# The last expert pass: down weights in eight quarter transfers, read-back behind the third quarter

## The chip, the cores and the metric

One core of a Trainium2 chip runs the whole step. The metric is the time of one execution on the device in microseconds (us). All times are offsets from the first instruction of the profiled execution unless they are durations.

## What is computed

One layer of a hybrid decoder runs for 520 tokens (512 of a prompt, 8 single-token samples) with D = 1024. The first two thirds of the time go to mixing branches, and none of that is touched. What the change touches is the mixture of experts at the end, and the sum that follows it. In the reference, cut to that:

```
combine = one_hot(group) * top-2 weights            # 32 experts, 2 per token
for gi in range(4):                                 # 4 groups of 8 experts
    gate = einsum('td,edf->tef', t, w_gate[gi])     # D 1024 -> 512
    up   = einsum('td,edf->tef', t, w_up[gi])
    act  = silu(gate) * up * combine[:, gi, :, None]
    y    = y + einsum('tef,efd->td', act, w_down[gi])   # 512 -> 1024
x = x + y ;  y_out = rmsnorm(x, norm_final)
```

## The kernel before, in words

The experts are taken two at a time, in 16 passes ("pairs", `NPAIR`). Each pass handles 64 token slots of either expert, so 128 rows. A pass on TensorE is `experts(n)` (L1104): 32 gate matmuls from `e_gate`, 32 up matmuls from `e_up` (both through the helper `two`, whose matmuls carry line L1095), the gathering of the next pass's tokens (L1066), a transpose of the activations (L1137), and 32 down matmuls from `e_down[0]` and `e_down[1]`. (The counts are records of the profile.) The down matmuls accumulate over four row blocks `f` of the down weights into two column halves `hf`. Before the change they run in the order: row blocks 0 and 1 for both halves, then row blocks 2 and 3 for both halves. Semaphore `y_mm` counts the finished halves. ScalarE (L1847) and VectorE (L2606) then scale each half into `y_sb`, and GpSimd (`store_pass`, L2016) scatters `y_sb` to rows of `y_rows` in HBM.

The last pass (`last_of` set) gathers nothing. Its result stays in `y_sb[1]` and is not stored. In place of the gathers, TensorE makes a one-hot matrix `oh_t` (L1120) and brings the residual rows of the first two of five token tiles into PSUM (`own(0)`, `own(1)`, L1101).

All weights are loaded by SyncE (SP) in `load_pair` (L632 on) through one queue: `e_gate` (4 MB by its shape), `e_up` (4 MB), and `e_down[0]`, `e_down[1]` (2 MB each; L649, L650). There is one buffer of each, so a load waits until the pass before has finished with it: the gate load for `gate_mm`, the up load for `gu_mm`, the down loads for `y_mm`. Passes 0 and 1 have issue code of their own (`load_pair(0)`, `load_second`). A loop issues passes 2 to 15.

Behind the loop SP waits until the last store has landed (`y_free`, counted up by GpSimd at L2013), and issues five reads of `y_rows` into `yt` (L805). Each takes 104 tokens with two rows of 4 KB, 832 KB in all. The final stage runs over these five token tiles. GpSimd adds the two rows of each token for tiles 0 and 1 (L2050), VectorE for tiles 2 to 4 (L2628). TensorE turns the sum into PSUM (`turned_sum`, L1454), adds the last pass's rows by the one-hot matrix (`last_rows`, L1464), and sums squares (L1475, L1479). ScalarE makes the root, VectorE scales (L2634), and SP stores each tile of the output (L809). `turned_sum(0)` stands right behind the last down matmuls on TensorE, and it waits for GpSimd's add of tile 0.

```
sp.wait_ge(y_free, rounds * NPAIR + 1)
for t in range(NT):
    sp.dma_start(yt[:, t, :, :], y_rows...[t]).then_inc(yt_loaded[t], 16)
```

Of the kernel before, what the change touches and what calls it, by code (L numbers as in the profile page):

```python
# [37 lines left out]
NE = NG * EPG  # L38
DE = 512
# [3 lines left out]
NPAIR = NE // 2  # L43
# [230 lines left out]
def build_step(nc, a, o):  # L274

    ctx = ExitStack()
    with ctx:
        def sem(name):
            return ctx.enter_context(nc.semaphore(name))
# [138 lines left out]
        y_sb = [place(f"y_sb{i}", [128, D], "RA", i * D) for i in range(2)]  # L418
# [21 lines left out]
        e_gate = place("e_gate", [128, 2, KD, DE], "HT")  # L440
        e_up = place("e_up", [128, 2, KD, DE], "RAW")
        e_down = [place("e_down0", [128, DE // 128, D], "CQ"), place("e_down1", [128, DE // 128, D], "RAW", 8192)]
# [29 lines left out]
        fill = moe_buf("fill", [128, 16])  # L472
# [12 lines left out]
        act_t = moe_z("act_t", [128, DE // 128, 128])  # L485
# [12 lines left out]
        pp = [ctx.enter_context(nc.psum_tensor(f"pp{i}", [128, 2, 512], F32)) for i in range(4)]  # L498
# [22 lines left out]
        ring_loaded = [sem(f"ring_loaded{i}") for i in range(4)]  # L521
# [18 lines left out]
        zeroed, st_zeroed = sem("zeroed"), sem("st_zeroed")  # L540
# [11 lines left out]
        h_consts, rstd_parts, pair_ready = sem("h_consts"), sem("rstd_parts"), sem("pair_ready")  # L552
        gain_ready = sem("gain_ready")
        oh_mm, oh_ready = sem("oh_mm"), sem("oh_ready")
        y_blank, no_rows, y_zero = sem("y_blank"), sem("no_rows"), sem("y_zero")
        lg_ready, lg_exp, hit_ready, rank_mm, rounds_set = (sem(n) for n in (
            "lg_ready", "lg_exp", "hit_ready", "rank_mm", "rounds_set"))
        eg_loaded, eu_loaded = sem("eg_loaded"), sem("eu_loaded")
        ed_loaded = [sem(f"ed_loaded{i}") for i in range(2)]
        sel_ready, rows_mm, rows_ready = sem("sel_ready"), sem("rows_mm"), sem("rows_ready")  # L560
        gather_mm, xt_ready = sem("gather_mm"), sem("xt_ready")
        gate_mm, gu_mm, silu_done, act_ready = (sem(n) for n in ("gate_mm", "up_mm", "silu_done", "act_ready"))
        at_mm, at_out, y_mm = sem("act_turned_mm"), sem("act_turned_out"), sem("y_mm")
        y_act, y_dve = sem("y_left_half"), sem("y_right_half")
        y_stored, y_free = sem("y_stored"), sem("y_free")
        row_step = sem("row_step")
        half_mm = sem("half_mm")
        eg_rest, ed_rest = raw_loaded[0], raw_loaded[1]
        eg_rest_in, ed_rest_in = (16 * len(range(i, NBLK, 3)) for i in range(2))
        yt_loaded = [sem(f"yt_loaded{i}") for i in range(NT)]  # L570
# [26 lines left out]
        def _(sp):  # L597
# [32 lines left out]
            def pair(w, e, n):  # L630
                return a[w][bass.ds(e, n)].rearrange("o p (k n) -> p o k n", o=n, n=DE if w != "w_down" else D)

            def load_pair(e, used=None):

                if used is not None:
                    sp.wait_ge(gate_mm, used)
                    sp.dma_start(e_gate[:], pair("w_gate", e, 2)).then_inc(eg_loaded, 16)
                    sp.wait_ge(gu_mm, used)
                else:
                    sp.wait_ge(tile_mm, 2 * NBLK)  # L640
                sp.dma_start(e_up[:], pair("w_up", e, 2)).then_inc(eu_loaded, 16)
                if used is not None:
                    sp.wait_ge(y_mm, 2 * used)
                else:
                    sp.wait_ge(router_mm, 1)
                    sp.dma_start(e_gate[:], pair("w_gate", e, 2)).then_inc(eg_loaded, 16)
                    mmed(sp, ("f_norm",))
                    mmed(sp, ("sd_outer", NH - 1))
                sp.dma_start(e_down[0][:], pair("w_down", e, 1)[:, 0]).then_inc(ed_loaded[0], 16)  # L649
                sp.dma_start(e_down[1][:], pair("w_down", e + 1, 1)[:, 0]).then_inc(ed_loaded[1], 16)  # L650

            def load_second():

# [36 lines left out]
            for ev in SCHEDULE:  # L690
# [37 lines left out]
                elif e in ("s_score", "s_value"):  # L728
                    n = ev[1] + (NS if e == "s_value" else 0)
                    if n + 4 < 2 * NS:  # L730
                        load_kv(n + 4)
                elif e == "kk":
                    n = ev[1]
# [57 lines left out]
            load_pair(0)  # L791
            load_second()

            with sp.Fori(2, NPAIR) as p:
                load_pair(p * 2, p)

            sp.wait_ge(rounds_set, 1)
            rounds = sp.value_load(n_rounds[0:1, 0:1], min_val=1, max_val=9)
            with sp.If(rounds > 1):
                with sp.Fori(1, rounds) as r:  # L800
                    with sp.Fori(0, NPAIR) as p:
                        load_pair(p * 2, r * NPAIR + p)
            sp.wait_ge(y_free, rounds * NPAIR + 1)
            for t in range(NT):
                sp.dma_start(yt[:, t, :, :], y_rows.rearrange("(t p c) n -> t p c n", c=2, t=NT)[t])\  # L805
                    .then_inc(yt_loaded[t], 16)
# [13 lines left out]
        def _(pe):  # L820
# [283 lines left out]
            def experts(n, first_of=None, last_of=None):  # L1104
# [39 lines left out]
                pe.wait_ge(at_out, n + 1)  # L1144
                pe.wait_ge(y_act, n + 1)
                pe.wait_ge(y_dve, n + 1)
                for i in range(2):
                    pe.wait_ge(ed_loaded[i], (n + 1) * 16)
                if first_of is None:
                    pe.wait_ge(ed_rest, ed_rest_in + 32)  # L1150
                nf = DE // 256
                for fh in range(2):
                    for hf in range(2):
                        cs = slice(hf * 512, (hf + 1) * 512)
# [735 lines left out]
        def _(pool):  # L1890
# [3 lines left out]
            for ev in SCHEDULE:  # L1894
# [112 lines left out]
                elif e == "moe":  # L2007
# [22 lines left out]
                    pool.wait_ge(y_zero, ROWS_ZEROED)  # L2030
                    for i in range(4):
                        pool.wait_ge(out_s0[i], 32)
                    nc.gpsimd.memset(fill[:, 3:4], 0.0).then_inc(y_blank, 1)
                    nc.gpsimd.memset(y_sb[1][:], 0.0).then_inc(y_blank, 1)
                    pool.wait_ge(y_blank, 2)
                    nc.gpsimd.memset(fill[:, 1:2], 0.0).then_inc(y_free, 1)
                    pool.wait_ge(no_rows, 1)
                    with pool.Fori(0, rounds) as r:
# [682 lines left out]
```

## Time and profile before

| | us |
|---|---|
| median of 3 runs (lowest, highest) | 1384.88 (1384.71, 1386.62) |
| span of the profiled execution, first to last instruction | 1385.7 |
| TensorE busy with matmuls | 1295.6 |
| VectorE, ScalarE, GpSimd busy | 485.1, 451.6, 141.1 |

The page gives no time of its own for the profiled execution beside its span. The span lies inside the three runs, 0.8 us over their median, so it stands for a usual run. A line of the timeline tells start, duration, engine, source line, operation, tiles and count. In brackets it tells how long the engine sat idle before it and what ended that. A line of the chain of waits tells what the end of the program hung on at each moment.

### The profile page before, as it was taken

The page shows a single profiled execution, that of the slowest core. Times are in us where ns is not written, and L with a number is a line of the kernel's source. Part 1 is how long each engine was busy: PE and PEld are TensorE (multiplying, and loading weights), DVE is VectorE, ACT ScalarE, POOL GpSimd, SP SyncE. Part 2 cuts the span into 40 slices and gives each one's busy share as a digit, 9 for nine tenths or more (in the row PEclk, how much of TensorE's full clock was granted, in tenths as well). Part 3 has the DMA queues.
Part 4 walks back from the last instruction along what each step waited for, and adds up shares of the span by engine and source line. Part 5 has one row for each costly group of instructions (what it writes and reads, how often), then busy time and mean ns, then how long its engine had stood idle before and what let it go on. Part 6 is the DMA issues. An engine that isn't in the chain of part 4 may idle for free.

```text
span 1385.7 us, 24097 instructions
## 1 busy us (share of the span) xinstructions
PE 1295.6 (93%) x10407; PEld 1011.1 (73%) x10407; DVE 485.1 (35%) x882; ACT 451.6 (33%) x775; POOL 141.1 (10%) x208
## 2 busy tenths in 40 slices
PE   3999999899999998989999899999999999999997
PEld 3999988688999998779999888544454444454435
DVE  6332243433346556742344876210010100010003
ACT  5532223443234466344447664101111111011012
POOL 2320000000122211100111112010000000000010
PEclk9999999999999999989999999999999999999999
DMA  5235327533162133432113347899999999999983
GB/s 213 74 108 163 116 94 316 212 140 120 64 222 92 61 100 100 132 100 84 54 39 112 151 154 321 329 401 429 429 431 431 431 431 428 429 431 431 429 284 83
DMA packets 67152, 317.69 MB, mean 229 GB/s; under 512 B 29987, under 2 KB 38563, under 8 KB 44277
## 3 DMA queue, kind: packets, MB, share of 16 engines
q1 hardware_dynamic: 64765, 312.54, 57.8%
q0 software_dynamic: 2304, 3.94, 0.7%
q8 instruction: 65, 1.06, 0.3%
q14 instruction: 18, 0.15, 0.0%
HBM read 295.80 MB, written 25.10 MB: 232 GB/s over the span
## 4 chain that ended last, share of the span: by engine, by line
PE 66%; DMA 20%; DVE 6%; ACT 5%; issue 2%; SPq 0%; POOL 0%; DVEq 0%; ACTq 0%
PE pp L900 34%; DMA e_up<-in_w_up 17%; PE pp L1095 14%; PE pp L1066 2%; PE pp L950 2%; DMA e_down<-in_w_down 1%; DVE w_l L2069 1%; PE pp L1269 1%; PE pp L1289 1%; DMA raw<-in_w_blk 1%; PE pp L1297 1%; ACT w_h L1510 1%; PE pp L1202 1%; PE pp L1454 1%; PE pp L1464 1%
## 5 line engine op out<-in xcount | busy, mean ns | idle before, releaser
L900 PE MATMUL pp<-ht_h,w_h 128*128 128x260 f32 x1280 | 270.6, 293 | 9.1 <-DVE ht_l L2188 9.1
L900 PE MATMUL pp<-ht_h,w_l 128*128 128x260 f32 x1280 | 260.4, 285 | 0.0
L900 PE MATMUL pp<-ht_l,w_h 128*128 128x260 f32 x1280 | 260.4, 285 | 0.0
L900 PEld LDWEIGHTS pp<-ht_h,w_h 128*128 128x128 f32 x1280 | 200.6, 192 | 14.6 <-issue 14.0
L900 PEld LDWEIGHTS pp<-ht_l,w_h 128*128 128x128 f32 x1280 | 200.5, 192 | 0.0
L900 PEld LDWEIGHTS pp<-ht_h,w_l 128*128 128x128 f32 x1280 | 200.1, 191 | 0.0
L2069 DVE TENSOR_TENSOR w_l<-raw,w_h 128x2048 fp32r<-128x2048 f32 x52 | 120.8, 2324 | 103.6 <-ACT w_h L1510 103.5
L1095 PE MATMUL pp<-e_up,xt 128*64 128x512 f32 x512 | 116.6, 609 | 18.1 <-DMA e_up<-in_w_up 18.1
L1095 PE MATMUL pp<-e_down,act_t 128*64 128x512 f32 x512 | 115.1, 602 | 3.3 <-DMA e_down<-in_w_down 3.3
L1510 ACT ACTIVATE w_h<-raw 128x2048 fp32r<-128x2048 f32 x52 | 99.5, 1914 | 56.7 <-PE pp L900 53.1
L1095 PE MATMUL pp<-e_gate,xt 128*64 128x512 f32 x512 | 112.6, 592 | 1.2 <-ACT xt L1830 1.2
L1095 PEld LDWEIGHTS pp<-e_up,xt 128*64 128x64 f32 x512 | 36.3, 140 | 96.1 <-issue 67.7
L1066 PE MATMUL pp<-sel,h2p 104*128 104x128 bf16 x1800 | 105.4, 219 | 0.0
L1066 PEld LDWEIGHTS pp<-sel,h2p 104*128 104x128 bf16 x1800 | 101.9, 98 | 0.2
L1095 PEld LDWEIGHTS pp<-e_gate,xt 128*64 128x64 f32 x512 | 36.8, 137 | 73.8 <-issue 73.5
L1095 PEld LDWEIGHTS pp<-e_down,act_t 128*64 128x64 f32 x512 | 36.3, 138 | 70.2 <-issue 68.7
L2594 DVE SCALAR_TENSOR_TENSOR act_r<-pp,slot_r,sg 128x512 f32<-128x512 f32 x16 | 12.0, 751 | 213.2 <-PE pp L1095 213.2
L2606 DVE TENSOR_SCALAR y_sb<-pp,slot_w 128x512 f32<-128x512 f32 x16 | 12.0, 751 | 202.7 <-PE pp L1095 202.7
L2135 DVE SCALAR_TENSOR_TENSOR cacc<-xpad,params,cacc 128x512 f32<-128x512 f32 x72 | 62.1, 863 | 56.2 <-ACT cacc L1566 54.5
L1842 ACT ACTIVATE act_t<-pp 128x512 f32<-128x512 f32 x16 | 9.6, 597 | 199.7 <-PE pp L1137 199.7
L2013 POOL TENSOR_TENSOR fill<-fill 128x1 f32<-128x1 f32 x47 | 16.3, 353 | 435.8 <-DVE y_sb L2606 273.3
L1563 ACT ACTIVATE xpad<-pp 128x520 f32<-128x520 f32 x24 | 14.5, 605 | 77.5 <-PE pp L900 77.4
(451 smaller groups left out, 1685.8 us busy)
## 6 DMA issues: line engine op xcount, KB each, us to landing
e_up<-in_w_up SPq DMA_DIRECT2D x16, 4096.0 KB, 22.6
e_gate<-in_w_gate SPq DMA_DIRECT2D x15, 4096.0 KB, 20.8
e_down<-in_w_down SPq DMA_DIRECT2D x30, 2048.0 KB, 15.6
raw<-in_w_blk SPq DMA_DIRECT2D x52, 1024.0 KB, 5.1
kv_ring<-in_cache_k SPq DMA_DIRECT2D x8, 1024.0 KB, 5.6
kv_ring<-in_cache_v SPq DMA_DIRECT2D x8, 1024.0 KB, 4.8
s_ring<-in_state_gdn SPq DMA_DIRECT2D x16, 512.0 KB, 5.3
y_rows<-zero_y SPq DMA_DIRECT2D x10, 416.0 KB
```

The source lines that it names most:

```text
L900: last = mm(dst, w_[:, k, cs], x_[:, k, ts], start=(k == 0 and q == 0), stop=(k == KD - 1 and q == 2))
L950: last = mm(out[:, u, :], lhs(u), rhs(u), start=True, stop=True)
L1066: last = mm(pp[0][:, k // 4, (k % 4) * 128:(k % 4 + 1) * 128], src[:, t, k * 128:(k + 1) * 128], sel[:, t, :, :], start=(i == 0), stop=(i ...
L1095: last = mm(out[rows], lhs[:, rows], w, start=start, stop=stop, skip_group_check=True)
L1202: last = mm(ob[:, c, :], av_tok[:, c, g * 128:(g + 1) * 128], ws_t[:, g, :], start=False, stop=(c == NCH - 1))
L1269: last = mm(dst, qc[:, 2 * h + dc, c * CH:(c + 1) * CH], mk[:, 2 * h + dc, :], start=(dc == 0), stop=(dc == 1))
L1289: last = mm(side[:, dc, :], mv[:, mt, cc:cc + 128], prob_t[:, mt, :], start=(mt == 0), stop=(mt == 1))
L1510: fn(w_h[b % 2][:], raw[b % 3][:], ACT.Copy).then_inc(hi_ready, 1)
L1563: fn(whole(xpad[t % 2][:, 3:3 + T]), ps, ACT.Copy).then_inc(conv_copy, 1)
L2013: return tt(fill[:, 4 + i:5 + i], fill[:, 3:4], fill[:, 3:4], ALU.mult)
L2069: tt(w_l[b % 3][:], raw[b % 3][:], w_h[b % 2][:].bitcast(F32), ALU.subtract).then_inc(lo_ready, 1)
L2135: ins = stt(c_[:, 0:SEQ], x_[:, tap:tap + SEQ], param("w_conv", 4 * SLOT[t] + tap), c_[:, 0:SEQ], ALU.mult, ALU.add)
```

## The change

The loads of the last pass come from a new function, `load_last`. Its gate and up loads are as before. Its down weights go out as eight transfers of 512 KB, ordered by row block (quarter) `f`, with both experts of a quarter beside each other. Quarters 0 to 2 count on `ring_loaded[0..2]` (semaphores that the earlier stages are done with, at 128), quarter 3 on `ed_loaded`. In the last pass TensorE waits for each quarter by itself and takes the row blocks outermost: for each `f`, both column halves. When the matmuls of the third quarter (`f` = 2) are done it counts `last_quarter` up, and SP waits for that, beside `y_free`, ahead of the five reads of `y_rows`. The semaphore `y_blank` goes, and GpSimd uses `zeroed` (at 3 by then) in its place.

```diff
-        y_blank, no_rows, y_zero = sem("y_blank"), sem("no_rows"), sem("y_zero")
+        no_rows, y_zero = sem("no_rows"), sem("y_zero")
...
+        quarter_loaded, quarter_in = ring_loaded, 128
+        last_quarter = sem("last_quarter")
...
+            def load_last(used):
+
+                sp.wait_ge(gate_mm, used)
+                sp.dma_start(e_gate[:], pair("w_gate", NE - 2, 2)).then_inc(eg_loaded, 16)
+                sp.wait_ge(gu_mm, used)
+                sp.dma_start(e_up[:], pair("w_up", NE - 2, 2)).then_inc(eu_loaded, 16)
+                sp.wait_ge(y_mm, 2 * used)
+                for f in range(DE // 128):
+                    for i in range(2):
+                        sp.dma_start(e_down[i][:, f], pair("w_down", NE - 2 + i, 1)[:, 0, f])\
+                            .then_inc(quarter_loaded[f] if f < DE // 128 - 1 else ed_loaded[i], 16)
...
-            with sp.Fori(2, NPAIR) as p:
+            with sp.Fori(2, NPAIR - 1) as p:
                 load_pair(p * 2, p)
+            load_last(NPAIR - 1)
...
-                    with sp.Fori(0, NPAIR) as p:
+                    with sp.Fori(0, NPAIR - 1) as p:
                         load_pair(p * 2, r * NPAIR + p)
+                    load_last(r * NPAIR + (NPAIR - 1))
             sp.wait_ge(y_free, rounds * NPAIR + 1)
+            sp.wait_ge(last_quarter, rounds)
             for t in range(NT):
...
                 pe.wait_ge(y_act, n + 1)
                 pe.wait_ge(y_dve, n + 1)
+                nf = DE // 256
+                if last_of is not None:
+                    for f in range(2 * nf):
+                        if f < 2 * nf - 1:
+                            pe.wait_ge(quarter_loaded[f], quarter_in + (last_of + 1) * 32)
+                        else:
+                            for i in range(2):
+                                pe.wait_ge(ed_loaded[i], (n + 1) * 16)
+                        for hf in range(2):
+                            cs = slice(hf * 512, (hf + 1) * 512)
+                            last = two(pp[2][:, hf, :], act_t[:, f, :], e_down[0][:, f, cs], e_down[1][:, f, cs],
+                                       f == 0, f == 2 * nf - 1)
+                            if f == 2 * nf - 1:
+                                last.then_inc(y_mm, 1)
+                        if f == nf - 1:
+                            last.then_inc(half_mm, 1)
+                        if f == 2 * nf - 2:
+                            last.then_inc(last_quarter, 1)
+                    return
                 for i in range(2):
                     pe.wait_ge(ed_loaded[i], (n + 1) * 16)
...
-                    nc.gpsimd.memset(fill[:, 3:4], 0.0).then_inc(y_blank, 1)
-                    nc.gpsimd.memset(y_sb[1][:], 0.0).then_inc(y_blank, 1)
-                    pool.wait_ge(y_blank, 2)
+                    nc.gpsimd.memset(fill[:, 3:4], 0.0).then_inc(zeroed, 1)
+                    nc.gpsimd.memset(y_sb[1][:], 0.0).then_inc(zeroed, 1)
+                    pool.wait_ge(zeroed, 5)
```

## Rows read from the trace of the kernel before

**Rows 1.** The page's second part: the span in 40 slices, clock and transfer rate.
```profile
PEclk9999999999999999989999999999999999999999
...
GB/s 213 74 108 163 116 94 316 212 140 120 64 222 92 61 100 100 132 100 84 54 39 112 151 154 321 329 401 429 429 431 431 431 431 428 429 431 431 429 284 83
```

**Rows 2.** The chain of waits, 1200 to 1386 us: start, duration, what.
```profile
1242.39 22.64 DMA e_up<-in_w_up
...
1272.20 23.39 DMA e_up<-in_w_up
...
1318.85 0.02 issue
...
1319.41 20.10 DMA e_down<-in_w_down
...
1339.75 8.78 PE pp L1095 x32
1348.54 1.96 PE pp L1454 x16
...
1352.28 1.79 PE pp L1454 x16
```

**Rows 3.** The timeline: pass 13's down, pass 14's up matmuls, then the last pass's end.
```profile
1279.47 7.09 PE L1095 MATMUL pp<-e_down,act_t 128*64 128x512 f32 x32
...
1295.64 8.78 PE L1095 MATMUL pp<-e_up,xt 128*64 128x512 f32 x32 [2.22 <-DMA e_up<-in_w_up]
...
1334.91 1.56 PE L1101 MATMUL pp<-x,consts 128*128 128x416 f32 x4
1335.11 0.60 ACT L1842 ACTIVATE act_t<-pp 128x512 f32<-128x512 f32 x1 [8.07 <-PE pp L1137]
...
1339.75 8.78 PE L1095 MATMUL pp<-e_down,act_t 128*64 128x512 f32 x32 [3.28 <-DMA e_down<-in_w_down]
```

**Rows 4.** The timeline: last loads, the read-back, and the adds that wait for it.
```profile
1318.86 0.35 SPq L649 DMA_DIRECT2D e_down<-in_w_down  x1
...
1319.41 0.34 SPq L650 DMA_DIRECT2D e_down<-in_w_down  x1
...
1331.31 0.18 POOL L2013 TENSOR_TENSOR fill<-fill 128x1 f32<-128x1 f32 x1 [9.85 <-DMA y_rows<-y_sb,rows_of]
1331.52 2.31 SPq L805 DMA_DIRECT2D yt<-y_rows  x5
...
1343.63 2.35 POOL L2050 TENSOR_TENSOR yt<-yt 104x1024 f32<-104x1024 f32 x1 [12.14 <-DMA yt<-y_rows]
...
1347.81 2.35 POOL L2050 TENSOR_TENSOR yt<-yt 104x1024 f32<-104x1024 f32 x1 [1.84 <-DMA yt<-y_rows]
...
1351.89 1.22 DVE L2628 TENSOR_TENSOR yt<-yt 104x1024 f32<-104x1024 f32 x1 [2.56 <-DMA yt<-y_rows]
```

**Rows 5.** Stretches of 2 us: five engines' busy time, then clock, DMA share, GB/s.
```profile
1296.00:1298.00 2.00, 2.00 (x8) 0.54 (x6) 0.00 (x0) 0.00 (x0) 0.00 (x0) 0.66 1.02 430
1298.00:1300.00 2.00, 2.00 (x8) 0.60 (x6) 0.00 (x0) 0.00 (x0) 0.38 (x2) 0.50 0.94 401
...
1340.00:1342.00 2.00, 2.00 (x9) 0.69 (x7) 0.00 (x0) 0.00 (x0) 0.00 (x0) 0.75 0.81 193
1342.00:1344.00 2.00, 2.00 (x8) 0.85 (x6) 0.00 (x0) 0.00 (x0) 0.37 (x1) 0.50 0.86 209
1344.00:1346.00 2.00, 2.00 (x10) 0.69 (x8) 0.00 (x0) 0.00 (x0) 1.98 (x1) 0.89 0.82 197
1346.00:1348.00 2.00, 2.00 (x12) 0.69 (x8) 0.00 (x0) 1.13 (x2) 0.19 (x1) 1.00 0.79 193
...
1350.00:1352.00 2.00, 2.00 (x20) 2.00 (x19) 0.11 (x1) 0.00 (x0) 0.16 (x1) 1.00 0.85 213
```

**Rows 6.** DMA issues by line: count, KB each, median us to landing.
```profile
e_down<-in_w_down SPq DMA_DIRECT2D x30, 2048.0 KB, 15.6
...
t_lo<-inv_rows SPq DMA_DIRECT2D x16, 32.0 KB, 1.8
```

More of the change, by code:

```diff
@@ L1150, in experts @@
                     pe.wait_ge(ed_rest, ed_rest_in + 32)
-                nf = DE // 256
                 for fh in range(2):
```

## The prediction

> **What bounds the kernel now.** I read the page's slices first. From the 27th to the 38th of the 40 slices the transfers run at 401 to 431 GB/s almost without a break, and in the last two the rate falls to 284 and 83 [rows 1]: the expert passes are bound by their weight stream, and the end of the program is not. The change lies where the one state goes over into the other, so I read that place in the chain of waits. Until 1319 us it alternates between a weight transfer and the matmuls that waited for it. Then come the last down weights, issued at 1319.41 and landed 20.10 us later, their 32 matmuls from 1339.75, and from 1348.54 the final stage on TensorE [rows 2]. The reader should see that everything behind 1348.54 hangs together on TensorE, so what the change is worth is the shift of that start, plus what the next tiles lose or gain.
>
> The timeline tells what else could end last there. TensorE is through with `own(1)` at 1334.91 + 1.56 = 1336.47, and the turned activations are there at 1335.71. It then sat idle 3.28 us for the down weights, and the 32 matmuls took 8.78 us where pass 13 had 7.09 [rows 3]. The difference, 1.69 us, is the clock: full up to about 1340, then 0.75 and 0.50 of 2.4 GHz (0.50 is 1.2 GHz) in the stretches behind the idle time, and full again from 1346. Pass 14's up matmuls at 1295.64, also 8.78 us, show the same behind an idle time of 2.22 us, with 0.66 and 0.50 [rows 3, 5]. A second path runs beside it. The read-back was issued at 1331.52, its first tile reached GpSimd at 1343.63, and the add of 2.35 us was done at 1345.98 [rows 4], 2.6 us before TensorE wanted it. **So the weights end last by only 2.6 us, and the read-back stands right behind them.** That slack is the number that the change has to be weighed against.
>
> **The change part by part.**
>
> *The gate and up loads* of the last pass are the same instructions behind the same waits. Straight code in place of a loop turn costs nothing as long as the stream has work queued, and it has over 10 us of it: a down transfer of 2048 KB waits a median of 15.6 us to land [rows 6], against 4.9 us for its bytes at 430 GB/s.
>
> *Eight issues instead of two.* SP spends 0.55 us on one (1318.86 to 1319.41) [rows 4], so the eight are out at 1318.86 + 8 x 0.55 = 1323.3. The stream gets to them later. The last two up loads on the chain landed at 1265.03 and 1295.59, and were issued 29.8 us apart [rows 2], so the last one is to land at about 1325.4 to 1326.2. Cost 0, covered by the up load; without that cover it would be 3.3 us.
>
> *When the quarters land.* Down weights are a third of a pass's 12 MB, so 9.9 to 10.2 us of stream. They would be complete at about 1335.3 to 1336.4, with quarters some 2.5 us apart, the third at 1333 to 1334. Before, the last came at 1339.5, and from 1331.5 on the read-back shared the engines. Smaller pieces could be slower, and no row shows 512 KB pieces of this tensor alone. One end is the stream's rate; the other is the read-back's 193 to 213 GB/s [rows 5], which makes each quarter 4.9 to 5.4 us and puts the third at 1340 to 1342.5. I take the stream's rate, the nearest row, as it is the same tensor on the same queue.
>
> *The down matmuls.* The word "as it lands" does not come true: TensorE is not free before 1336.47, when all or all but the last quarter are there. It starts at once, without the idle time and so at full clock: 7.09 us, ending at 1343.56 instead of 1348.54. That is 4.98 us won on TensorE. Three more semaphore waits, already met, cost no more than 0.02 us each (the issue piece at 1318.85) [rows 2]. Order `f` outermost keeps the 32 matmuls. The left half of the result is finished later than before in relation to the right one, but both scalings then run in time in which TensorE waits (next point).
>
> *The read-back.* This is the moved step. SP now holds five reads until the third quarter's matmuls are done: 1336.47 + 3/4 x 7.09 = 1341.79, issue at 1341.8. Before it was 1331.52. So the reads go out **10.3 us later**. Behind the wait on SP stand only these reads and the output stores, which wait for the final stage in any case. But GpSimd, VectorE and, through them, TensorE wait for the reads.
>
> How long does the first take? Tiles 0, 1 and 2 landed 4.18 and 4.08 us apart (1343.63, 1347.81, 1351.89, each ending an idle time on this transfer) [rows 4], and from 1340 to 1352, with the down weights all in, the transfers made only 193 to 213 GB/s at a DMA share of 0.79 to 0.86 [rows 5]: 832 KB in 4.13 us is 206 GB/s, so that is the read's own rate and not the weights' fault. The fixed part comes from one of the smallest transfers, 32 KB in 1.8 us [rows 6]. Together 5.9 us. Lower end: 1.8 us and the bytes at 431 GB/s, 3.8 us. Upper end: the 12.1 us of before, part of which went by behind the down weights, which are in now. I take 5.9, since the 4.13 us were seen twice with nothing else in flight. Tile 0 lands at 1347.75, its add ends at 1350.1, and TensorE starts the final stage at about **1350.2, against 1348.54: 1.65 us later**. Of the 4.98 us won, nothing is left.
>
> *The clock.* TensorE is idle from 1343.56 to 1350.2, 6.6 us, longer than the two idle times (2.2 and 3.28 us) that were each followed by half clock worth 1.69 us. I take 1.69 us for it. Lower end 0 (the stretch could pass within the idle time), upper end twice that, 3.4 us. Before, this price was paid inside the down matmuls and stands in the 4.98.
>
> *The next tiles.* `turned_sum(1)` began 3.74 us after `turned_sum(0)` (1352.28) [rows 2]. Now it is 1350.2 + 3.74 + 1.69 = 1355.6. Its own tile lands at 1347.75 + 4.13 = 1351.9 and is added by 1354.3, so it isn't late; without the clock's price it would be the later one, and the shift 2.0 us. Tiles 2 to 4 land at 1356, 1360 and 1364, ahead of TensorE's turn for them, which moves back with the rest. The semaphores renamed on GpSimd cost nothing: the same two memsets and one wait stand ahead of the first pass's store.
>
> **Sum**: -4.98 (down matmuls without idle time and half clock) + 6.64 (waiting for the first read and its add) + 1.69 (half clock in the final stage) = **+3.35 us** on the span of 1385.7. The span is 0.8 us over the median; set against the median of 1384.88 the forecast is **1388.2 us**.
>
> The Trainium skill (DMA: Bandwidth & Descriptors, section Rules for kernel authors) asks for at least 1 MiB per transfer, so it speaks against quarters of 512 KB. By an estimate from that page's fit (section Anatomy of one DMA: 2.0 us plus bytes at 436 GB/s), and if nothing overlapped, six pieces would take 19 us, the third quarter would land at about 1345 and the sum would be some 5 us larger. The rows speak against taking it so: transfers queued behind each other on this queue ran at 429 to 431 GB/s for most of the passes [rows 1].
>
> **Rivals.**
>
> *Read-back at full rate (not slower).* The reads are slow in the trace only because they followed close on other transfers; alone and behind a drained queue the first runs at the stream's 431 GB/s. Then tile 0 lands at 1341.8 + 3.8 = 1345.6, its add ends at 1347.95 and TensorE starts at 1348.0: -0.5 us with the clock kept, +1.2 with half clock, so 1384.4 to 1386.1, no change that can be told. It decides from a first read of under 5.4 us on: landed before 1347.2, the shift with half clock stays under 2.8 us. Against it: 193 to 213 GB/s from 1340 on, when nothing else was in flight [rows 5]. Chance 0.10. The same fit of the Trainium skill's DMA page gives this read 4.0 us, which would be this rival; the spacing of 4.1 us between landings, without any fixed part, disagrees with it.
>
> *Clock kept.* The reads are as slow as forecast, but the half clock passes while TensorE is idle, when it costs nothing: +2.0 us, 1386.9. Against it: both longer idle times in the passes were paid for afterwards. Chance 0.06.
>
> *Small pieces are slow.* Quarters come at the 193 GB/s end, the third at 1342.5, its matmuls end at 1344.3 and not at 1341.8, all reads are 2.5 us later, and the sum is +5.9, 1390.8. It decides from a third quarter landing after 1340.0 on. For it: no down transfer is cut so small in this trace. Chance 0.05.
>
> *A faster end.* Even with the clock kept, 2.8 us less would need the final stage to start at 1345.7 and the first read to land by 1343.3, 1.5 us after its issue, under the 1.8 us of a transfer of 32 KB [rows 6]. No row allows it; 0.05 is left for a shift of the weight stream that I don't see.
>
> **How the numbers follow.** A measurement here can tell about 0.2%, 2.8 us. The forecast has 0.74. Of that about 0.14 lies under +2.8 us, as a first read that is 0.55 us shorter, or a half clock that partly passes in the idle time, is enough. Slower: 0.60 + 0.05 = 0.65. Same: 0.14 + 0.10 + 0.06 = 0.30. Faster: 0.05. The range takes in the full-rate rival below (1384.4) and, above, the double clock price with half a microsecond more of latency (3.35 + 1.69 + 0.55 = +5.6, 1390.5); most of the slow pieces lies outside it, and so does the upper end of the first read.
>
> **What would show it.** Right: no idle time before the last 32 down matmuls, these at about 7.1 us; SP's five reads 5.3 us behind their start; GpSimd's first add about 6 us behind that; TensorE idle over 5 us before L1454 with that read as releaser, then clock 0.5. Wrong: the first read landing within 4 us, down matmuls that wait for a quarter, or a final stage that starts before 1348.5.

## The result, and the profile after

The changed kernel took **1391.47 us** in the median (1389.13 to 1393.90, 4 runs), beside 1384.80 us (1382.91 to 1386.62, 4 runs) for the kernel before: a ratio of 1.0046, 95% interval 1.0024 to 1.0068, or 6.67 us more. A second set of runs of the same kernel, on another chip, gave 1.0071 [1.0053, 1.0089]. So the change costs time, as forecast, but more of it: 1391.47 lies above the range's upper end of 1390.5.

The profiled execution after has a span of 1387.3 us and a time of 1389.13. That is only 1.6 us over the span of before, and it would mislead to stop there: `own(1)` ended at 1332.27 in it and at 1336.47 in the one of before, so the stretch ahead of the change happened to be 4.2 us shorter. (In other runs with the changed last pass that point lies anywhere up to 1339.18, in `e11_rows128_held`.) All comparisons of profiles below therefore count from the end of the last pass's `own(1)`, where the two kernels part.

The page's second part, clock and transfer rate in 40 slices, after (compare [rows 1]):

```profile
PEclk9999999999999999989999999999999999999989
...
GB/s 212 77 106 163 115 116 304 219 124 121 64 219 92 61 99 99 132 99 84 55 39 139 126 182 362 321 413 430 430 431 431 432 422 430 431 430 431 417 191 109
```

The weight stream holds its rate to slice 38 in both (417 here, 429 before). Slice 39, which has the stretch of the change in it, is slower (191 against 284), and the clock has a dip there that before doesn't show. Such slices are 35 us wide, so the readings below come from finer views.

The chain of waits after, 1325 to 1390 us (start, duration, what; compare [rows 2]):

```profile
1330.88 1.40 PE pp L1118 x4
1332.27 5.33 PE pp L1112 x24
...
1337.66 7.10 DMA yt<-y_rows
...
1344.83 2.35 POOL yt L2085
...
1347.22 3.74 PE pp L1489 x16
1350.97 2.92 PE pp L1499 x16
1353.89 1.79 PE pp L1489 x16
```

Where the 20 us of `e_down` stood, the chain now runs through three quarters of the down matmuls, a read of 7.10 us and GpSimd's add. The down weights are off it, and the read-back is on it.

The timeline after (start, duration, engine, line; in brackets the idle time before and its releaser; compare [rows 3, 4]):

```profile
1313.93 4.29 SPq L663 DMA_DIRECT2D e_down<-in_w_down  x8
...
1332.20 7.09 PE L1112 MATMUL pp<-e_down,act_t 128*64 128x512 f32 x32
1337.66 2.43 SPq L822 DMA_DIRECT2D yt<-y_rows  x5
1344.83 2.34 POOL L2085 TENSOR_TENSOR yt<-yt 104x1024 f32<-104x1024 f32 x1 [20.38 <-DMA yt<-y_rows]
1347.22 3.74 PE L1489 MATMUL pp<-consts,yt 104*128 104x104 f32 x16 [7.93 <-POOL yt L2085]
1349.33 2.36 POOL L2085 TENSOR_TENSOR yt<-yt 104x1024 f32<-104x1024 f32 x1 [2.16 <-DMA yt<-y_rows]
...
1353.84 1.22 DVE L2663 TENSOR_TENSOR yt<-yt 104x1024 f32<-104x1024 f32 x1 [13.75 <-DMA yt<-y_rows]
```

The down matmuls have no idle time in front and take 7.09 us: the idle time and the half clock of [rows 3] are gone. Then TensorE stands still for 7.93 us until the first add. The reads land at 1344.83, 1349.33 and 1353.84, that is 4.50 and 4.51 us apart.

Stretches of 2 us after (columns as in [rows 5]):

```profile
1340.00:1342.00 2.00, 0.00 (x0) 0.00 (x0) 0.09 (x1) 0.47 (x1) 0.00 (x0) 1.00 0.87 209
1342.00:1344.00 2.00, 0.00 (x0) 0.00 (x0) 0.00 (x0) 0.00 (x0) 0.00 (x0) 0.75 0.81 180
1344.00:1346.00 2.00, 0.00 (x0) 0.00 (x0) 0.00 (x0) 0.00 (x0) 1.17 (x1) 0.50 0.86 193
...
1350.00:1352.00 2.00, 2.00 (x11) 2.00 (x11) 0.00 (x0) 0.00 (x0) 1.69 (x1) 0.50 0.90 205
1352.00:1354.00 2.00, 2.00 (x15) 2.00 (x14) 0.16 (x1) 0.07 (x1) 0.00 (x0) 0.69 0.74 172
1354.00:1356.00 2.00, 2.00 (x21) 2.00 (x20) 1.07 (x1) 0.79 (x1) 0.00 (x0) 1.00 0.89 205
```

The reads make 180 to 209 GB/s although nothing but the five of them is in flight. The clock falls to 0.50 (1.2 GHz) while TensorE is idle and is whole again only after 1353: 10.2 us of half clock, 6.0 us of them behind TensorE's restart at 1347.22, where before had 3.4 us.

Counted from the end of `own(1)`, the final stage's first matmul starts after 14.95 us (before: 12.0), the second tile's after 21.5 (before: 15.7), and the last vector instruction ends after 51.2 (before: 45.4). The three steps add up: 2.95 us more at the first tile, 2.85 more up to the second, and hardly anything behind it. **5.8 us** in the profiles, against a forecast of 3.35.

### The profile page after: what moved, and what is told of

Same layout as the page of the kernel before. It is cut to its first block, busy times and chain, and to the rows that moved or that the text cites. A ratio compares the mean times of both kernels' runs of the same rounds, so it can differ in the third digit from the quotient of the medians.

```text
span 1387.3 us, 24095 instructions
## 1 busy us (share of the span) xinstructions
PE 1292.2 (93%) x10407; PEld 1007.1 (73%) x10407; DVE 485.0 (35%) x882; ACT 451.5 (33%) x775; POOL 141.5 (10%) x208
## 4 chain that ended last, share of the span: by engine, by line
PE 66%; DMA 19%; DVE 7%; ACT 5%; issue 2%; SPq 0%; POOL 0%; DVEq 0%; ACTq 0%
PE pp L917 33%; DMA e_up<-in_w_up 17%; PE pp L1112 14%; PE pp L1083 2%; PE pp L967 2%; DVE w_l L2104 1%; PE pp L1304 1%; PE pp L1324 1%; DMA raw<-in_w_blk 1%; PE pp L1332 1%; ACT w_h L1545 1%; PE pp L1489 1%; PE pp L1499 1%; PE pp L1012 1%; PE pp L1237 1%
```

## The experiments

One theory and its rivals were put to the chip. The theory is the one of the prediction: the hold on SP puts the slow reads on the path, and half clock comes on top. The rivals are: that the quarters or the new order of the down matmuls cost something themselves; that the slow reads are due to where the stored rows lie, or to the state in which the hold leaves the queue; and that the execution profiled before was not a usual one. Each median stands beside the runs of the kernel before on the same chip. The distances are from profiles, counted from the end of `own(1)` as above.

**The hold alone, taken out and put in.** `e1_no_hold`:

```diff
-            sp.wait_ge(last_quarter, rounds)
```

> The changed kernel without SP's wait for the third quarter; the eight quarter transfers and the row-block order stay. Theory A (the held read-back is the whole loss): the five reads go out when the last store has landed, 5 to 8 us before TensorE is through with own(1); the first tile is added some 9.5 to 10 us after that point, and the final stage starts there, where the kernel before needed 12.07 us: 2.2 to 2.5 us faster than before with the clock kept, 0.5 to 0.8 us faster with half clock behind an idle time of some 2.5 us; 1382.3 to 1384.3 us against 1384.8. Rival B (half of the loss comes from the eight transfers or from code ahead of the last pass): still 2 to 4 us slower than before, 1387 to 1389 us.

Measured: 1387.32 us, ratio 1.0016 [1.0002, 1.0031]. The chain of waits, then two lines of the timeline:

```profile
1327.70 17.44 DMA yt<-y_rows
1345.21 2.35 POOL yt L2084
1347.60 2.54 PE pp L1488 x16
...
1336.80 7.09 PE L1111 MATMUL pp<-e_down,act_t 128*64 128x512 f32 x32
1347.60 2.54 PE L1488 MATMUL pp<-consts,yt 104*128 104x104 f32 x16 [3.71 <-POOL yt L2084]
```

The expectation of theory A missed: the time lies where rival B put it. The profile tells what A had left out. Released early, as in the kernel before, the reads share the engines with the quarters. The quarters are in time (the down matmuls start at once), and the first read takes 17.44 us and ends the wait. The final stage starts 10.7 us behind `own(1)`, 1.3 us earlier than before, but behind 3.71 us of idle time and with half clock, and the last vector instruction ends after 45.8 us against 45.4. So 4 to 7 us of the loss go with the hold (6.67 or, in the second set of runs, 9.4 us against 2.8), and quarters without hold gain nothing over before: now the read is late in place of the weights. The profile accounts for 0.4 us of the 2.8 that remain on medians (interval 0.3 to 4.3); where the rest comes from isn't shown.

`e2_hold_only`, in the kernel before, with its whole transfers and its old order (the semaphores renamed as in the change):

```diff
+            sp.wait_ge(last_quarter, rounds)
...
+                            if last_of is not None and fh and hf and f == nf:
+                                last.then_inc(last_quarter, 1)
```

> The kernel before with the hold alone: whole down transfers and the old order of the matmuls, but SP waits for three quarters of the last down matmuls ahead of the reads. Theory A: as slow as the changed kernel within 1 us, some 5 to 7 us over the kernel before (1390 to 1392 us), with the down matmuls at 7.1 us and without idle time before them, since the reads no longer share the engines with the down weights. Rival B (the eight transfers carry half of the loss): only about 3 us over the kernel before, 1388 us.

Measured: 1393.72 us, ratio 1.0072 [1.0053, 1.0090]. A line of the chain, then the timeline:

```profile
1330.66 6.18 PE pp L1097 x28
...
1330.60 7.09 PE L1097 MATMUL pp<-e_down,act_t 128*64 128x512 f32 x32
...
1346.05 3.74 PE L1458 MATMUL pp<-consts,yt 104*128 104x104 f32 x16 [8.36 <-POOL yt L2054]
1349.58 3.62 PE L1468 MATMUL pp<-oh_t,y_sb 128*128 128x104 f32 x16
```

**The hold alone makes the whole loss**, 9.2 us over the kernel before, where rival B expected about 3. Whole transfers behind it leave the down matmuls without idle time and at 7.09 us too, so cutting the weights in quarters did nothing for them that the hold didn't do. The hold is not quite the same, though. In the old order the matmul that releases the reads is the 28th of the 32 and not the 24th, so it lasts 0.85 us longer (6.18 us on the chain against 5.33). The median came out 2 us above the expectation. Half clock that went on for 23.9 us in the profiled execution would make more than that, but the other runs have no profile.

**Holding until the weights are there, no longer.** `e3_landing`:

```diff
-            sp.wait_ge(last_quarter, rounds)
+            for i in range(2):
+                sp.wait_ge(ed_loaded[i], 16 * NPAIR)
```

> The changed kernel with SP waiting for the landing of the last quarter in place of the third quarter's matmuls. Theory A: the reads go out about 5 us earlier than in the changed kernel, within 0.5 us of TensorE being free; the first tile takes 7.1 us again, is added 9.9 us after TensorE was free, and the final stage starts some 2 us earlier than before (12.07 us), 5 us earlier than in the changed kernel (14.95 us): 1383 to 1385 us. Rival B: 3 us slower than before or more.

Measured: 1385.95 us, ratio 1.0011 [0.9997, 1.0026]. The timeline:

```profile
1336.57 7.09 PE L1113 MATMUL pp<-e_down,act_t 128*64 128x512 f32 x32
1336.57 3.45 SPq L823 DMA_DIRECT2D yt<-y_rows  x5
1343.99 2.34 POOL L2086 TENSOR_TENSOR yt<-yt 104x1024 f32<-104x1024 f32 x1 [16.54 <-DMA yt<-y_rows]
1346.38 2.03 PE L1490 MATMUL pp<-consts,yt 104*128 104x104 f32 x16 [2.72 <-POOL yt L2086]
```

The reads go out beside the start of the down matmuls instead of 5.4 us behind it, TensorE's idle time falls from 7.93 to 2.72 us, and there is no half clock: the final stage starts 9.7 us behind `own(1)`, and the last vector instruction ends after 44.1 us. What remains is the read itself, 7.4 us. The profile does what was expected; the median is 1 us above the expectation and can't be told from the kernel before (1384.51 on that chip).

**What the half clock costs.** `e4_busy` and `e5_filled` keep TensorE busy behind the down matmuls with products that nobody reads, 18 and 9 of them:

```diff
+                    for i in range(18):
+                        mm(pp[3][:, 0, 0:4 * TT].rearrange("p (k n) -> p k n", k=4), const("ident"),
+                           x1[:, 0:4, 0:TT], start=True, stop=True)
```

> The changed kernel with 18 matmuls more behind the last down matmuls, into a bank that nobody reads, so that TensorE has work for about 7 us of the 7.9 us in which it waits for the first read. Theory A with the half clock as its second part: the final stage starts at the same distance from the down matmuls, but its first two groups take 3.7 us together and not 6.7 us; 2.9 us faster than the changed kernel, so some 1388.5 us. If the half clock were no part of it: no change against the changed kernel, 1391.5 us.

Measured: 1395.00 us, ratio 1.0081 [1.0064, 1.0098]: a failed experiment, as the 18 products took 12.84 us, past the read, and became the wait themselves. It shows only that no half clock followed. So half as many:

> The changed kernel with 9 matmuls more (not 18) behind the last down matmuls; the 18 took 0.70 us each and ran past the read's landing by 5 us. Nine take 6.3 us of the 7.9 us of waiting. Theory C: the final stage starts where it does in the changed kernel (14.95 us behind own(1), within 0.3 us), at full clock, and needs 33.4 us from there to the end instead of 36.3: 2.9 us faster than the changed kernel or more where its half clock is longer; 3 us over the kernel before, some 1387.5 us. Rival (the wait, not the clock, is all of it): as the changed kernel, 1391 us.

Measured: 1390.51 us, ratio 1.0034 [1.0022, 1.0045]. The timeline:

```profile
1343.41 6.55 PE L1183 MATMUL pp<-x,consts 128*128 128x416 f32 x18
1348.88 2.34 POOL L2088 TENSOR_TENSOR yt<-yt 104x1024 f32<-104x1024 f32 x1 [20.41 <-DMA yt<-y_rows]
1351.27 2.03 PE L1492 MATMUL pp<-consts,yt 104*128 104x104 f32 x16 [1.31 <-POOL yt L2088]
```

The first group takes 2.03 us instead of 3.74, and the clock is 1.00 throughout. Beside it on the same chip ran the changed kernel once more, `after_again`:

> The changed kernel once more, on the chip of the next three. Theory C (the two terms that were too small are the first read, 7.1 us and not 5.9, and the half clock in the final stage, which is of no fixed length): median again 5 to 8 us over the kernel before, runs spread over 4 us or more, and in the profile the first read at about 7 us; the final stage from its first matmul to the end takes 33.4 us plus half of the time at half clock that falls into it. Rival D (the size of the loss was chance of the first four runs): 2 to 4 us over the kernel before, as forecast.

Measured: 1394.83 us (1390.09 to 1398.32, 6 runs), ratio 1.0071 [1.0053, 1.0089]. The difference, 1394.83 - 1390.51 = **4.3 us, is what the half clock costs on medians**. (The two profiles differ by 2.5 us, 51.7 against 49.2 to the last vector instruction; that of `after_again` is the fastest of its six runs.) The other 5.1 us (1390.51 against 1385.42) remain with a full clock, behind the wait for the reads. In `e5_filled` the second tile starts 4.49 us behind the first: at full clock its own read is the later one.

**Is the rest the add on GpSimd?** `e6_dve_adds` is `e3_landing` with the first two tiles' adds on VectorE (1.22 us in place of 2.35):

```diff
-                        if t < 2:
-                            pe.wait_ge(f_summed, KD - 2 + t + 1)
-                        else:
-                            pe.wait_ge(y_sum, t - 1)
+                        pe.wait_ge(y_sum, t + 1)
...
+                    add_rows(0)
+                    add_rows(1)
```

> The kernel with the wait for the landing, and VectorE adding tiles 0 and 1 too (1.22 us each) in place of GpSimd (2.35 us each). Theory: the final stage starts 1.1 us earlier than there (8.6 us behind own(1) instead of 9.74), its second tile 1.1 us earlier too; 1.2 us faster than that kernel, 1384.5 to 1385 us, level with the kernel before within 0.2%. Rival (VectorE is late for another reason): no change against that kernel, 1386 us.

Measured: 1385.50 us, ratio 0.9998 [0.9984, 1.0013]. The final stage starts 9.0 us behind `own(1)`, 0.7 less than in `e3_landing`, but this execution had 6.8 us of half clock behind an idle time of only 1.99 us, and nothing was left of it (45.7 us to the last vector instruction). With three products as filling as well (`e8_landing_filled`):

> The changed kernel with the reads behind the last quarter's landing, VectorE adding all five tiles, and three filling matmuls (0.7 us each) behind the down matmuls. Theory C: no half clock behind the down matmuls, the final stage starts 9 us behind own(1), its second tile 3.9 us later (when its add is done), and from own(1) to the last vector instruction it takes about 42.8 us, against 45.4 before and 45.7 in the kernel with VectorE adds and no filling: 2.6 us faster than before, about 1382.5 us. Rival (the clock's share is small on average): level with the kernel before, 1385 us.

Measured: 1383.97 us, ratio 0.9987 [0.9968, 1.0006]. The profile does what was expected, 42.5 us from `own(1)` to the last vector instruction; the time can't be told from no change.

**Was the profile of before usual?** `before_again` is the kernel before, unchanged.

> The kernel before once more, for a second look at its last pass. The prediction added its sum to the median, but took the terms from one execution, whose last down matmuls held 1.69 us of half clock behind the wait for the weights. If that is usual: again an idle time of about 3 us and 8.8 us of down matmuls, and 45.4 us from the end of own(1) to the last vector instruction. If it was a slow case: the down matmuls at 7.1 us or a shorter idle time, and 43.5 to 44 us, which would put 1.5 to 2 us more between the two kernels than the prediction counted.

Measured: 1387.42 us, one run.

```profile
1339.88 8.55 PE L1095 MATMUL pp<-e_down,act_t 128*64 128x512 f32 x32 [3.15 <-DMA e_down<-in_w_down]
```

Idle time 3.15 us, matmuls 8.55, 45.1 us to the last vector instruction: a second execution of the base shows the same wait and nearly the same price of it (1.46 us against 1.69).

**Why are the reads slow?** `e7_source` reads the same shape from an input tensor, so that the stored rows are left out of the sum:

```diff
-                sp.dma_start(yt[:, t, :, :], y_rows.rearrange("(t p c) n -> t p c n", c=2, t=NT)[t])\
+                sp.dma_start(yt[:, t, :, :], a["w_blk"].rearrange("b p n -> (b p) n")[t * TT:(t + 1) * TT].rearrange("p (c n) -> p c n", c=2))\
```

> The changed kernel with the five reads taken from the input w_blk in place of y_rows, in the same shape (104 rows of 8 KB in one piece); the stored rows are left out of the sum. If the reads are slow because of where y_rows lies: 2.5 to 3 us from landing to landing and a first read of about 5 us. If they are slow because of their shape (104 rows): 4.1 to 4.5 us from landing to landing and 7 us for the first, as in the changed kernel.

Measured: 1394.21 us, one run. The timeline:

```profile
1342.43 2.47 SPq L822 DMA_DIRECT2D yt<-in_w_blk  x5
1349.20 2.34 POOL L2085 TENSOR_TENSOR yt<-yt 104x1024 f32<-104x1024 f32 x1 [20.95 <-DMA yt<-in_w_blk]
1353.60 2.35 POOL L2085 TENSOR_TENSOR yt<-yt 104x1024 f32<-104x1024 f32 x1 [2.06 <-DMA yt<-in_w_blk]
```

4.40 us between landings, as in the changed kernel: the stored rows are not the cause. `e9_split` (in `e8_landing_filled`) cuts each read in 96 and 8 partitions:

```diff
-                sp.dma_start(yt[:, t, :, :], y_rows.rearrange("(t p c) n -> t p c n", c=2, t=NT)[t])\
-                    .then_inc(yt_loaded[t], 16)
+                for ps in (slice(0, 96), slice(96, TT)):
+                    sp.dma_start(yt[ps, t, :, :], y_rows.rearrange("(t p c) n -> t p c n", c=2, t=NT)[t, ps])\
+                        .then_inc(yt_loaded[t], 16)
```

> The kernel before this one in the list with each read cut into 96 and 8 partitions. If the 13 engines that 104 rows go to are what makes the reads slow, 16 engines for 96 rows give a landing every 3.4 to 3.7 us instead of 4.4, the first read takes 6 us instead of 7, and the time falls by 1 us more, about 1381.5 us. If the rate has another limit: 4.4 us or more from landing to landing, and no change or a loss of up to 1 us from ten issues instead of five.

Measured: 1384.21 us, ratio 0.9997 [0.9982, 1.0013]. VectorE's adds in the timeline:

```profile
1345.00 1.23 DVE L2661 TENSOR_TENSOR yt<-yt 104x1024 f32<-104x1024 f32 x1 [1.49 <-DMA yt<-y_rows]
1349.16 1.22 DVE L2661 TENSOR_TENSOR yt<-yt 104x1024 f32<-104x1024 f32 x1 [2.93 <-DMA yt<-y_rows]
```

Still 4.16 us, and that with the DMA share at 0.94 to 1.10 while the reads alone ran, where it was 0.80 to 0.90 with uncut ones. `e10_rows128` then reads 128 partitions of the same 8 KB rows, again from an input:

```diff
-        yt = place("yt", [TT, NT, 2, D], "RA", 2 * D)
+        yt_all = place("yt", [128, NT, 2, D], "RA", 2 * D)
+        yt = yt_all[0:TT]
...
+                sp.dma_start(yt_all[:, t, :, :], a["w_blk"][t].rearrange("p (c n) -> p c n", c=2))\
```

> The changed kernel with the five reads taken from blocks of the input w_blk in the shape in which the weights are read: 128 rows of 8 KB (1 MB) in place of 104 rows (832 KB); the stored rows are left out of the sum. If the 104 rows are what makes the reads slow: 2.5 to 3 us from landing to landing although each is a quarter larger, and a first read of 5 us. If the limit lies elsewhere (the place of yt, reads behind a drained queue): 5 us or more from landing to landing, as the bytes grow by a quarter over 4.4 us.

Measured: 1387.14 us, one run beside one of before at 1382.91. The timeline, then a stretch of 2 us:

```profile
1342.87 4.78 POOL L2086 TENSOR_TENSOR yt<-yt 104x1024 f32<-104x1024 f32 x2 [19.40 <-DMA yt<-in_w_blk]
1347.70 1.23 DVE L2664 TENSOR_TENSOR yt<-yt 104x1024 f32<-104x1024 f32 x1 [7.20 <-DMA yt<-in_w_blk]
...
1342.00:1344.00 2.00, 0.00 (x0) 0.00 (x0) 0.00 (x0) 0.00 (x0) 1.13 (x1) 1.00 1.06 446
```

Tiles 0 and 2 land 4.83 us apart, so 1 MB lands every 2.4 us, where 832 KB took 4.50: **the shape with 104 partitions is what makes the reads slow**, at 189 GB/s against 434. The Trainium skill (DMA: Bandwidth & Descriptors, section Why a DMA increments its semaphore by 16 and not by 1) says that a transfer runs on the largest number of engines up to 16 that divides the slowest dimension of both its sides. That is 13 for 104 and 16 for 96; the DMA shares of 0.80 to 0.90 in the changed kernel and of 0.94 to 1.10 in `e9_split` agree. By an estimate from it the rate would be 13/16 of 430, or 349 GB/s, and the 96 partitions of `e9_split` would run at the full one. Neither rate is seen, so the number of engines isn't the cause, or not the whole of it, and what else there is stays open.

**The two put together.** Tiles 0 to 3 read 128 partitions of the real rows (24 more than needed), with the change's hold (`e11_rows128_held`), with the hold of `e3_landing` (`e12_rows128_landing`), and in the kernel before (`e13_rows128_before`):

```diff
-                sp.dma_start(yt[:, t, :, :], y_rows.rearrange("(t p c) n -> t p c n", c=2, t=NT)[t])\
+                n = 128 if t < NT - 1 else TT
+                sp.dma_start(yt_all[0:n, t, :, :], y_rows[2 * TT * t:2 * TT * t + 2 * n].rearrange("(p c) n -> p c n", c=2))\
```

> The changed kernel, reading the real rows of tiles 0 to 3 as 128 rows of 8 KB (the 24 rows over belong to the next tile and are not used) and tile 4 as 104. If the slow shape of the reads is what made the held read-back dearer than forecast: first read 4.8 us instead of 7.0 to 7.1, the final stage 12.6 us behind own(1) instead of 14.9, idle time of TensorE 5.6 us instead of 7.9 and half clock still behind it; 2.4 us faster than the changed kernel or more, 3 to 5 us over the kernel before (1388 to 1390 us). If the wait itself with its half clock is the loss: as the changed kernel, 6 to 9 us over the kernel before.

> The kernel with the reads behind the last quarter's landing, and the same 128 rows in a read. The first tile lands 4.8 us behind the issue and is added 7.1 us behind own(1), when the down matmuls (7.05 us) end: TensorE does not wait at all, no half clock, and from own(1) to the last vector instruction it takes 40.4 to 40.6 us against 45.1 to 45.4 before. 4.7 to 5 us faster than before, about 1380 us. If the hold were harmless by itself, this kernel and the held one would be within 1 us of each other; I expect 8 us between them.

> The kernel before with 128 rows in a read and nothing else: two whole down transfers, reads as soon as the last store has landed. If the slow reads are what keeps the tail of the down weights (they landed at 1339.5 with the reads beside them, 1336.5 without): the down weights land 1 to 3 us earlier, the final stage starts up to 3 us earlier, 1382 to 1384 us. If the reads in full width take more of the engines from the weights: the weights land as late or later, and no change, 1385 us.

Measured: 1390.99 us, ratio 1.0039 [1.0024, 1.0053]; 1381.97 us, 0.9979 [0.9966, 0.9993]; and **1381.38 us, 0.9971 [0.9956, 0.9987]**. With the change's hold the timeline and two stretches of 2 us show

```profile
1344.58 2.61 SPq L824 DMA_DIRECT2D yt<-y_rows  x5
1349.41 4.79 POOL L2087 TENSOR_TENSOR yt<-yt 104x1024 f32<-104x1024 f32 x2 [19.42 <-DMA yt<-y_rows]
1351.81 3.74 PE L1491 MATMUL pp<-consts,yt 104*128 104x104 f32 x16 [5.60 <-POOL yt L2087]
...
1354.00:1356.00 2.00, 2.00 (x12) 2.00 (x11) 1.23 (x1) 0.00 (x0) 0.20 (x1) 0.50 1.02 430
1358.00:1360.00 2.00, 2.00 (x20) 2.00 (x20) 0.00 (x0) 0.86 (x1) 0.00 (x0) 1.00 0.81 193
```

and the chain of `e13_rows128_before`, the kernel before with nothing changed but the reads' shape:

```profile
1302.15 23.23 DMA e_up<-in_w_up
...
1325.43 7.09 PE pp L1097 x32
1332.52 1.59 PE pp L1103 x4
...
1335.95 7.02 PE pp L1097 x32
1342.96 1.96 PE pp L1456 x16
```

Both shapes stand in this one execution: the rate falls from 430 to 193 GB/s when only the fifth read, of 104 partitions, is left. A read that takes 4.8 us does not save the hold: TensorE still waits 5.60 us and still comes back at half clock, and the median stays 6.1 us over before, in the range expected for the case that the wait itself is the loss. (Its profile is 2.3 us better than that of the changed kernel, 49.0 against 51.2 us to the last vector instruction, so the shape has a part in the size of the loss.) `e12_rows128_landing`, which differs from it in the hold alone, is 9.0 us faster. And without any hold, quarters or new order, the last down matmuls of `e13_rows128_before` follow on `own(1)` at once, at full clock, and the final stage follows on them 6.95 us behind `own(1)`. The last vector instruction ends after 40.4 us, against 45.4. The stretch in which `own(1)` runs tells why. The first line is the kernel before, where the reads were issued and the last down weights not yet complete; the second is `e13_rows128_before`:

```profile
1334.00:1336.00 2.00, 2.00 (x10) 1.15 (x8) 0.89 (x2) 0.60 (x1) 0.00 (x0) 1.00 0.77 180
1334.00:1336.00 2.00, 2.00 (x11) 1.08 (x11) 0.41 (x1) 0.60 (x1) 0.00 (x0) 1.00 1.02 430
```

In the kernel before the last down weights weren't late by themselves; the slow reads beside them made them so. The wait that the change was built around goes when the reads get another shape. This version beats both kernels, by 3.5 us (1384.87 - 1381.38; by the interval 1.8 to 6.1) over before.

## Why the prediction was wrong in its size

The direction, the mechanism and its order held. The numbers that came out as forecast:

- *Down matmuls*: no wait for any quarter, 7.09 us, full clock. `e2_hold_only` had the same from whole transfers.
- *When the reads go out*: 1337.66, 5.4 us behind the start of the down matmuls at 1332.27 (forecast 5.3).
- *What ends last*: TensorE idle over 5 us, released by the first read's add (2.35 us), then clock 0.5.
- *The rivals*: full rate needed a first read under 5.4 us (it took 7.10), a kept clock is contradicted by 0.50 until 1352, and no quarter was waited for.

Two terms of the sum were mis-sized, and they carry 2.5 of the 3.3 us between the forecast of 3.35 and the 6.67 measured. A third step judged one of them by too short a spacing:

1. **The step "Together 5.9 us", the first read.** It took 7.10 us. The landings are 4.50 us apart and not 4.13, and the rest is 2.6 us and not 1.8. The spacing came from two intervals of one execution, in which the reads went out beside the last weights [rows 4]. Other executions of that kind show 3.34 (`before_again`) to 4.18; where the reads go out behind the weights, as with the hold, it is 4.27 (`e8_landing_filled`) to 4.56 (`after_again`). So the rows were of another case than the one forecast; why the two differ isn't shown. And the 1.8 us of a transfer of 32 KB were no measure of what one of 832 KB needs beside its bytes. That is 1.2 us, and TensorE's idle time became 7.93 us instead of 6.6, which is the 1.3 us more by which the first tile starts late (2.95 against 1.65).

2. **The step "I take 1.69 us for it", the half clock, with its upper end of 3.4.** It was taken from matmuls that ran partly at half clock, after idle times of 2.2 and 3.28 us, and carried over to a longer idle time unchanged. Here the first two groups took 3.74 + 2.92 = 6.66 us where they took 1.96 + 1.78 = 3.74 before [rows 2]: 2.9 us in this profile, inside the upper end. On medians it is 4.3 us (`after_again` against `e5_filled`), above it: "twice that" had no row behind it.

3. **"without the clock's price it would be the later one, and the shift 2.0 us".** With a full clock, in `e5_filled`, the second tile did wait for its own read, 4.49 us behind the first. The step saw the mechanism, but from a spacing of 4.13. So taking the half clock away by filling gives back less than the clock alone would in the tiles behind it.

With the sizes of the profiles the sum would be 2.95 + 2.85 = 5.8 us. The medians differ by 6.67 us (interval 3.3 to 9.4) and on another chip by 9.4 (7.3 to 12.3). That the second lies above 5.8 isn't explained by the distances of its profiled run, 51.7 us, which is its fastest, at a mean clock of 0.986; its slowest, 1396.83 and 1398.32 us, had 0.976. A longer half clock in those executions would fit that, as in the 23.9 us of `e2_hold_only`, but no profile of those runs shows it.

One sentence of the prediction could have been taken further. It said that 206 GB/s "is the read's own rate and not the weights' fault". That the reads are slow by themselves was right, but the reverse was not asked: whether the weights' lateness was the reads' fault. `e13_rows128_before` says that it was.

## What to carry to other kernels

When a transfer at a stage's border is late, look at what shares the engines with it in that stretch, and at that one's rate: here the transfer that ended last was held up by a smaller one of a slow shape, and padding that from 104 to 128 partitions gained 3.5 us, where the change lost 6.7. A hold that protects one transfer puts the whole of the held one on the path as soon as there is less work behind it than it takes to land; waiting for the landing rather than for the work on it costs nearly nothing (`e12_rows128_landing` against `e13_rows128_before`: 0.6 us). And an idle time that a change opens on TensorE is to be priced with a range for the half clock behind it. One row is not enough for it: here half clock of 6.8 us followed on an idle time of 1.99 us (`e6_dve_adds`) and none on one of 2.72 us (`e3_landing`).

## What was not expected of the hardware

- **832 KB over 104 partitions of 8 KB rows move at under half the rate of 1 MB over 128**: 4.3 to 4.6 us from landing to landing behind the weights, against 2.4. Neither the source nor a cut into 96 and 8 partitions changed that; the cause stays open. The fit of the Trainium skill (DMA: Bandwidth & Descriptors, section Anatomy of one DMA), which it gives for transfers issued by GpSimd, makes estimates of 4.0 us for the first and 4.4 for the second. These, issued by SP and with only the other four in flight, took 7.10 and 4.73, so it suits the second and not the first.
- **The half clock behind an idle time is not one length.** It lasted 3.4 us (before, `e1_no_hold`), 6.8 (`e6_dve_adds`, `e11_rows128_held`), 10.2 (after, `e7_source`) and 23.9 (`e2_hold_only`), counted from the fall of the granted clock, which in the longer cases lies up to 5 us ahead of TensorE's restart. The idle times were 1.99 to 8.36 us, and behind 2.72 us in `e3_landing` there was none. In `e2_hold_only` four groups of the final stage ran at half speed one after the other (3.74, 3.62, 3.62, 3.62 us). What sets the length was not found. Filled with products that nobody reads down to 1.31 us, the wait of the changed kernel left the clock at 1.00 (`e5_filled`).
- **Executions of one kernel scatter by more than the effect**: the kernel before by 1379.44 to 1390.54 us on one chip in 23 runs. A single profile's span, 1.6 us apart here, says little; distances within the stage changed say much more.
